# Norms, transposes and routers by token tile, and eight weight buffers in the first expert layer

**Profile.** How to read it: one execution, slowest core, us unless ns; L and a number is a source line. 1 busy time by engine, 2 the same in 40 slices (tenths; PEclk the granted TensorE clock), 3 DMA queues, 4 the chain that set the end, 5 groups by cost and what they waited for, 6 DMA issues and landing times.

```text
span 2275.0 us, 29091 instructions
## 1 busy us (share of the span) xinstructions
PE 1985.2 (87%) x12678; PEld 1041.8 (46%) x12678; DVE 732.9 (32%) x1446; ACT 256.8 (11%) x445; POOL 75.8 (3%) x50
## 2 busy tenths in 40 slices
PE   7988977666667678799999886999999999999988
PEld 5778942222222146477777554434334333233322
DVE  4585443233333356410433473101102111121102
ACT  3231101111111114301000000000000000000000
POOL 0042100000000000000000020000000000000000
PEclk9999978778887789999999996999999999999999
DMA  6201158999999952143432002999999999999995
GB/s 251 84 6 40 40 224 376 430 430 431 430 431 430 391 213 111 50 176 126 185 148 111 1 1 83 432 429 427 399 404 384 419 430 431 431 417 429 431 430 251
DMA packets 50981, 645.10 MB, mean 284 GB/s; under 512 B 8193, under 2 KB 10497, under 8 KB 12065
## 3 DMA queue, kind: packets, MB, share of 16 engines
q1 hardware_dynamic: 50848, 643.17, 67.4%
HBM read 642.10 MB, written 1.05 MB: 283 GB/s over the span
## 4 chain that ended last, share of the span: by engine, by line
PE 73%; DMA 13%; DVE 9%; issue 3%; ACT 2%; SPq 0%; POOLq 0%; POOL 0%; DVEq 0%; ACTq 0%
PE ps L813 71%; DMA slot<-in_moe_w_up 12%; DVE xn L2240 1%; PE ps L1408 1%; DVE hT L2244 1%; DVE dense_part L3294 1%; DVE xn L2281 1%; DVE x_sb L2247 0%; DVE hT L2240 0%; DVE sca L2240 0%; DVE xn L2244 0%; PE ps L972 0%; PE ps L1526 0%; ACT part L1853 0%; DVE hq L2240 0%
## 5 line engine op out<-in xcount | busy, mean ns | idle before, releaser
L813 PE MATMUL ps<-slot,xgT 128*32 128x512 f32 (+2 forms) x2368 | 406.2, 668 | 79.3 <-issue 41.2
L813 PE MATMUL ps<-hT,slot 128*128 128x256 f32 (+1 forms) x1408 | 311.0, 383 | 3.2 <-DVE hT L2244 3.2
L813 PEld LDWEIGHTS ps<-hT,slot 128*128 128x128 f32 (+1 forms) x1408 | 268.4, 191 | 47.0 <-issue 4.9
L813 PEld LDWEIGHTS ps<-slot,xgT 128*32 128x32 f32 (+2 forms) x2368 | 129.9, 132 | 347.1 <-issue 334.6
L813 PE MATMUL ps<-slot,xgh 128*64 128x512 f32 x1120 | 256.9, 601 | 8.5 <-DMA slot<-in_moe_w_up 6.3
L813 PE MATMUL ps<-slot,hTs 128*64 128x512 f32 (+2 forms) x1232 | 253.5, 595 | 0.9 <-DVE hTs L2781 0.9
L813 PEld LDWEIGHTS ps<-slot,hTs 128*64 128x64 f32 (+2 forms) x1232 | 80.4, 132 | 166.6 <-issue 166.6
L813 PEld LDWEIGHTS ps<-slot,xgh 128*64 128x64 f32 x1120 | 77.1, 137 | 150.6 <-issue 142.9
L813 PE MATMUL ps<-slot,hT 128*128 128x512 f32 (+1 forms) x320 | 138.0, 588 | 4.7 <-ACT hT L1853 3.6
L1853 ACT ACTIVATE sgx<-ps 64x512 f32<-64x512 f32 (+2 forms) x56 | 33.2, 593 | 733.0 <-PE ps L813 733.0
L813 PE MATMUL ps<-slot,hTq 128*32 128x512 f32 x512 | 93.1, 862 | 26.1 <-issue 25.7
(11 more groups left out here) (402 smaller groups left out, 1741.5 us busy)
## 6 DMA issues: line engine op xcount, KB each, us to landing
slot<-in_moe_w_gate SPq DMA_DIRECT2D x88, 2048.0 KB, 15.2
slot<-in_moe_w_up SPq DMA_DIRECT2D x88, 2048.0 KB, 18.1
slot<-in_moe_w_down SPq DMA_DIRECT2D x88, 2048.0 KB, 18.5
slot<-in_dffn_w_gate SPq DMA_DIRECT2D x7, 2048.0 KB, 7.7
slot<-in_dffn_w_up SPq DMA_DIRECT2D x7, 2048.0 KB, 12.5
slot<-in_dffn_w_down SPq DMA_DIRECT2D x7, 2048.0 KB, 7.8
slot<-in_w_in_tiles SPq DMA_DIRECT2D x6, 2048.0 KB, 8.5
slot<-in_att_w_in SPq DMA_DIRECT2D x3, 2048.0 KB, 11.7
```

The lines of the kernel that those rows point to most:

```text
L813: return nc.tensor.matmul(o, l, r, start=start, stop=stop)
```

**Timings so far.**

| what | value |
|---|---|
| time, median of 3 runs (lowest, highest) | 2277.67 us (2273.79, 2278.80) |
| profiled execution, its own time | 2276.74 us |
| its span | 2275.0 us |
| TensorE matmuls busy | 1985.2 us (87%) |
| VectorE busy | 732.9 us (32%) |
| ScalarE busy | 256.8 us (11%) |
| moved by DMA, mean rate | 645.10 MB, 284 GB/s |
| stretch 371 to 763 us (first expert layer) | TensorE busy 268.21 us of 392, granted clock 0.81, 430 GB/s |
| stretch 958 to 969 us (norm of the dense layer) | TensorE busy 4.67 us of 11 |
| stretch 1262 to 1272 us (norm of the SSM layer) | TensorE busy 3.94 us of 10 |
| stretch 1381 to 1391 us (norm of the second expert layer) | TensorE busy 3.74 us of 10 |
| stretch 1422 to 1838 us (second expert layer) | TensorE busy 415.36 us of 416, 414 GB/s |

**Task.**

```python
def _rms_norm(x, gain):
    xf = x.astype(jnp.float32)
    y = xf * lax.rsqrt(jnp.mean(xf * xf, axis=-1, keepdims=True) + EPS)
    return (y * gain.astype(jnp.float32)).astype(x.dtype)

# first block
h = rmsnorm(x, ln1_w)
p = h @ w_in
mix = concat(rwkv7_mixer(p[:RWKV_COLS]), gla_mixer(p[RWKV_COLS:]))
x = x + mix @ w_out
x = x + hier_moe(rmsnorm(x, ln2_w))       # 4 groups of 8 experts, width 512, top 2 of a token's group
x = rmsnorm(x, ln_f_w)
# second block
x = x + attention(rms_norm(x, att_norm)) @ w_out     # stick-breaking and latent heads
x = x + (silu(xn @ w_gate) * (xn @ w_up)) @ w_down   # xn = rms_norm(x, dffn_norm), width 3584
x = x + s5_glu(rms_norm(x, ssm_norm) @ w_in)
x = x + moe(rms_norm(x, moe_norm))        # 8 experts, width 3584, top 2
# an expert: (silu(xb @ w_gate[e]) * (xb @ w_up[e])) @ w_down[e]
```

**Modification.** All six norms go by tile and by half row: `sum_squares(t, c)` follows each addition to `x_sb`, tile 0 is scaled and released while tile 1 is still added up, the transposes and the copies to `hT` go by tile (four blocks of 128 columns in one bank instead of two blocks of both tiles), and both routers project, and find their top two, by tile. The attention's output projection goes by tile first, then by half row. The first expert layer gets slots 6 and 7, which hold gate and up of its last expert; of its first loads, up of expert 0 and gate and up of expert 1 are issued while the RWKV part ends. To make room, buffers that only the second expert layer uses share memory with others, and the scratch memory of the dynamic DMA is set to 8192.

```diff
+        slot += [sb(f"slot{i}", [P, KT, FC], stack=ffn) for i in (6, 7)]
+        hact_ = hact[:, :, :, :].rearrange("p a b c -> p (a b c)")
+        gq, uq = hact_[0:QUART, 0:FC], hact_[0:QUART, FC:2 * FC]
...
+        def weight_slot(e, j):
+            return 6 + j if e == N_E1 - 1 and j < 2 else 3 * (e % 2) + j
...
+            sp.wait_ge(s_filled, S_.at["rw1_h"] + 2)
+            weight(0, 1, u1)
+            sp.wait_ge(v_filled, V.at["rw1_o"] + 2)
+            weight(1, 0, g1)
+            weight(1, 1, u1)
             sp.wait_ge(mixed, 2)
             sp.wait_ge(wout_filled, 4)
             sp.dma_start(wr[:, :, 0:36], a["wr1"].rearrange("(t p) n -> p t n", p=P)).then_inc(router_in, 16)
-            for e in range(N_E1):
-                s = 3 * (e % 2)
-                if e >= 2:
-                    sp.wait_ge(gate_read, e - 1)
-                sp.dma_start(flat_slot(s), g1[e]).then_inc(slot_in[s], 16)
...
+            weight(0, 0, g1)
+            weight(0, 2, d1)
+            weight(1, 2, d1)
+            weight(N_E1 - 1, 0, g1)
+            weight(N_E1 - 1, 1, u1)
+            for e in range(2, N_E1):
+                if e < N_E1 - 1:
                     sp.wait_ge(gate_read, e - 1)
+                    weight(e, 0, g1)
                     sp.wait_ge(gu_read, e - 1)
+                    weight(e, 1, u1)
+                sp.wait_ge(down_read, e - 1)
+                weight(e, 2, d1)
...
-            def turn(n):
-                for j in range(4):
-                    b = V.claim(pe, n + j)
-                    for k in range(2):
-                        for t in range(TT):
...
+            def turn(name, t):
+                pe.wait_ge(normed, TT * NORMS.index(name) + t + 1)
+                for j in range(2):
+                    b = V.claim(pe, V.at[name] + 2 * t + j)
+                    for q in range(4):
+                        c = (4 * j + q) * P
+                        last = nc.tensor.transpose(b[:, q * P:q * P + P], xn[:, t, c:c + P], ident)
                     last.then_inc(V.filled, 1)
...
             def out_proj(names, n):
-                for c, name in enumerate(names):
-                    w = arrived(pe, name)
-                    for t in range(TT):
-                        project(V.claim(pe, n + 2 * c + t)[:, :], w, t, 0, 512).then_inc(V.filled, 1)
+                for t in range(TT):
+                    for c, name in enumerate(names):
+                        project(V.claim(pe, n + 2 * t + c)[:, :], arrived(pe, name), t, 0, 512).then_inc(V.filled, 1)
...
-            pe.wait_ge(normed, 2)
-            turn(V.at["ln2"])
-            V.landed(pe, V.at["ln2"] + 3)
+            turn_both("ln2")
             pe.wait_ge(router_in, 16)
-            b = V.claim(pe, V.at["route1"])
             for t in range(TT):
-                last = project(b[:, t * 36:t * 36 + 36], wr, t, 0, 36)
-            last.then_inc(V.filled, 1)
+                turned("ln2", t)
+                project(V.claim(pe, V.at["route1"] + t)[:, 0:36], wr, t, 0, 36).then_inc(V.filled, 1)
...
+            def sum_squares(t, c):
+                cols = slice(c * 512, c * 512 + 512)
                 own.settle()
+                own(vec.tensor_tensor_reduce(out=xn[:, t, cols], in0=x_sb[:, t, cols], in1=x_sb[:, t, cols], scale=1.0,
+                                             scalar=0.0, op0=ALU.mult, op1=ALU.add,
+                                             accum_out=st[:, 2 * t + c:2 * t + c + 1]))
...
+            def scale(name, t):
+                rooted_(f"{name}{t}")
+                do(vec.reciprocal(st[:, 84 + t:85 + t], st[:, 6 + t:7 + t]))
+                signal(ts(xn[:, t, :], x_sb[:, t, :], st[:, 84 + t:85 + t], ALU.mult), normed,
+                       TT * NORMS.index(name) + t + 1)
+
+            def turned(name, t, j):
+                b = V.take(dve, V.at[name] + 2 * t + j)
+                tt(hT[:, 4 * j:4 * j + 4, t * P:t * P + P], b[:, :].rearrange("p (k c) -> p k c", k=4),
+                   spread(pcol(name, 4 * j, 4), P), ALU.mult).then_inc(V.emptied, 1)
+
+            def first_normed(name):
+                mean(name, 0)
+                scale(name, 0)
+
+            def last_normed(name):
+                mean(name, 1)
+                turned(name, 0, 0)
+                scale(name, 1)
+                turned(name, 0, 1)
+                turned(name, 1, 0)
+                turned(name, 1, 1)
```

More of the change, by code:

```diff
@@ L366, in block_kernel @@
         router_in = sem("router_in")
-        slot_in = [sem(f"slot_in{i}") for i in range(6)]
+        slot_in = [sem(f"slot_in{i}") for i in range(8)]
         v_filled, v_emptied = sem("v_filled"), sem("v_emptied")
@@ L524, in block_kernel, with weight_load @@
         moe1_use = list(uses)
-        uses = [u + N_E1 // 2 for u in uses]
+        moe1_use += [0, 0]
+        uses = [u + N_E1 // 2 - (i in (3, 4)) for i, u in enumerate(uses)]
+        def weight_slot(e, j):
+            return 6 + j if e == N_E1 - 1 and j < 2 else 3 * (e % 2) + j
+        def weight_load(e, j):
+            return 16 * (moe1_use[weight_slot(e, j)] + (1 if weight_slot(e, j) > 5 else e // 2 + 1))
         for n, i in (("a3", 0), ("a0", 1), ("a1", 2), ("a2", 3), ("p0", 4), ("p1", 5)):
@@ L676, in block_kernel @@
         win = lambda i: a["w_in_tiles"][i]
-        ROOTS = ["ln1", "gla", "kk", "gn0", "gn1", "ln2", "halves", "lat", "heads", "dffn", "ssm", "moe"]
+        by_tile_ = lambda *names: [f"{n}{t}" for n in names for t in range(TT)]
+        ROOTS = by_tile_("ln1") + ["gla", "kk"] + by_tile_("gn", "ln2", "halves") + ["lat", "heads"] + \
+            by_tile_("dffn", "ssm", "moe")
         NORMS = ["ln1", "ln2", "att", "dffn", "ssm", "moe"]
@@ L730, in _, with weight @@
             g1, u1, d1 = a["moe_w_gate"], a["moe_w_up"], a["moe_w_down"]
+            def weight(e, j, src):
+                i = weight_slot(e, j)
+                sp.dma_start(flat_slot(i), src[e]).then_inc(slot_in[i], 16)
+            sp.wait_ge(s_filled, S_.at["rw1_h"] + 2)
[3 more added lines that the diff above has]
+            weight(1, 1, u1)
             sp.wait_ge(mixed, 2)
@@ L1185, in out_proj, with expert_hidden @@
             def out_proj(names, n):
-                for c, name in enumerate(names):
-                    w = arrived(pe, name)
-                    for t in range(TT):
-                        project(V.claim(pe, n + 2 * c + t)[:, :], w, t, 0, 512).then_inc(V.filled, 1)
-            def expert_hidden(parity, loaded, hid, vn, blocks):
+                for t in range(TT):
+                    for c, name in enumerate(names):
+                        project(V.claim(pe, n + 2 * t + c)[:, :], arrived(pe, name), t, 0, 512).then_inc(V.filled, 1)
+            def expert_hidden(parity, loaded, hid, vn, blocks, at=None):
                 vf, ve, vp = hid
-                gate, up = slot[3 * parity:3 * parity + 2]
-                pe.wait_ge(slot_in[3 * parity], 16 * loaded[0])
-                pe.wait_ge(slot_in[3 * parity + 1], 16 * loaded[1])
+                i = 3 * parity if at is None else at
+                gate, up = slot[i:i + 2]
+                pe.wait_ge(slot_in[i], 16 * loaded[0])
+                pe.wait_ge(slot_in[i + 1], 16 * loaded[1])
                 for f in blocks:
@@ L1217, in expert_down, with expert, hidden @@
                         last.then_inc(sf, 1)
-            def expert(parity, loaded, hid, out_, vn, sn):
-                expert_hidden(parity, loaded, hid, vn, range(4))
+            def expert(parity, loaded, hid, out_, vn, sn, at=None):
+                expert_hidden(parity, loaded, hid, vn, range(4), at)
                 expert_down(parity, loaded, hid, out_, vn, sn)
             def dense(x):
-                with pe.Fori(0, x.count * x.nfc // 2) as i:
+                hid, out_ = (x.hid_filled, x.hid_emptied, 0), (x.out_filled, x.out_emptied, 0)
+                pairs = x.count * x.nfc // 2
+                whole = pairs - 1 if x is moe1 else pairs
+                with pe.Fori(0, whole) as i:
                     for s in range(2):
                         k = [x.used[3 * s + j] + i + 1 for j in range(3)]
-                        expert(s, k, (x.hid_filled, x.hid_emptied, 0), (x.out_filled, x.out_emptied, 0),
-                               8 * i + 4 * s + 4, 8 * i + 4 * s + 4)
+                        expert(s, k, hid, out_, 8 * i + 4 * s + 4, 8 * i + 4 * s + 4)
+                if x is moe1:
+                    n = 8 * whole + 4
+                    expert(0, [x.used[j] + pairs for j in range(3)], hid, out_, n, n)
+                    expert(1, [1, 1, x.used[5] + pairs], hid, out_, n + 4, n + 4, 6)
             def gathered(x):
-                def hidden(bank, b, half, parity, arrived_):
-                    j = 3 * parity + half
+                def hidden(bank, b, half, parity, arrived_, at=None):
+                    j = (3 * parity if at is None else at) + half
                     pe.wait_ge(slot_in[j], 16 * arrived_)
@@ L1306, in one @@
```

(156 more changed lines are left out.)

98 lines of the change are left out of this document (42 added, 56 removed).

**Forecast.** Bounds: the serial stretch between layers, where TensorE waits for a norm, and the first expert layer's weight stream. 7.5 + 2.4 + 1.5 + 3 + 4.2 + 4.2 + 6.5 = 29.3 us, less about 2, gave 2250 us, range 2238 to 2262.

**Outcome.** Run time went down by 1.0%.

The changed kernel takes 2253.34 us in the median of 4 runs (2253.04 to 2258.38), the kernel before 2278.24 beside it: 24.9 us less, a ratio of 0.9899 with a 95% interval of 0.9879 to 0.9919. The profiled execution took 2253.04 us, with a span of 2251.3 us, 23.7 less than before.

What follows compares the result with a forecast made beforehand.

Steps and rivals of the forecast that it cites:

- The serial stretch of a norm: First expert layer, last addition to x until last hT write: 9.2 us would become 4.9, saving 4.2 us.
- 7.5 us up to the first expert: First expert layer's norm and router: 4.2 us from the norm plus about 3.3 from overlap of tile 0's router work.
- 6.5 forecast: Second router: 6.5 us saved, with its 7.0 us of matmuls halved on the path.
- the new stretch: First expert layer's norm after its last addition: tile 1's second half, mean, hT, scaling and transposes, 4.9 us in all.
- the forecast overlap: First expert layer's router: tile 0's matmuls and top-two steps overlap tile 1's work, worth about 3.3 us.
- The first norm: Gap at the kernel's first norm: 1.5 us saved.
- The attention's norm: Gap at the norm of the attention layer: 3 us saved.
- 2 us set aside for overlaps that don't come out: Whole kernel: about 2 us taken off the summed saving for overlaps not coming out fully.
- The slots: End of first expert layer: two added slots take two loads off, but only the last expert's 2.4 us wait goes.
- give nothing themselves: First expert layer: reading the first expert's gate starts the remaining stream, so early loads only make room for two added slots.
- The sum: Whole kernel: seven savings summed to 29.3 us, less about 2 us; predicted time 2250 us.
- The way to a slower time: Second expert layer, over 850 us, loses 4% through lower clock or worse interleaving: about 2285 us; slower given 0.02.

**Why the time fell by 24.9 us, and where the prediction was right or wrong.**

The main cause is that the norms, transposes and routers go by token tile. With that part alone, the weight loads as before, the kernel took 2259.8 us against 2276.9: 17.1 of the 24.9 us. With the slots and the early loads alone it took 2270.3 us: 6.5. The two add up to 23.6. The 95% intervals, 13.9 to 21.4 us and 5.5 to 10.9, don't overlap. (Both kernels also have the shared buffers and the smaller scratch memory, whose own effect was not measured.) A norm's work for tile 0 now runs while TensorE projects tile 1, and only half a row's squares, one scaling and tile 1's transposes are left behind the last addition: in the first expert layer the router's first matmul starts 3.8 us behind that addition, where it was 9.2. Four such stretches, of the two routers, the dense layer and the SSM layer, are together 22.6 us shorter in the trace.

**The serial stretch of a norm, 4.2 us saved each, and 7.5 us up to the first expert: right.** The first expert's first matmul comes 6.8 us sooner and the first slot is reloaded 7.4 us sooner, both measured from the mixer's last output projection; the dense layer's norm and the SSM layer's give 4.5 us each, and the second router 6.2 against 6.5 forecast. The prediction's own sum has a slip: the terms that it lists for the new stretch (0.8, 0.25, 0.7, 0.9 and 1.4 us) add up to 4.05 us and not to 4.9, so that they give 5.1 us saved instead of 4.2. Up to the routers' first matmuls 5.4 and 5.0 us were saved. As the second expert layer's first load waits for that routing, the whole layer of over 850 us moved forward with it.

**Within a router only part of the forecast overlap came.** The prediction had tile 0's router matmuls and top-two steps run beside tile 1's norm, worth 3.3 us. The matmuls don't: the program puts tile 1's transposes ahead of them in TensorE's stream (`turn_both`, then the router of both tiles), so both tiles' router matmuls run behind (6.05 and 6.64 us, against 5.37 and 7.01). Tile 0's top-two steps do run beside tile 1's router matmuls: from their end to the first expert it takes 8.8 us instead of 10.8. The rest came from the copies to `hT`, which all went under the transposes and these matmuls. The three parts of the 6.8 us at the first router are 5.4 saved ahead of its matmuls, 0.7 lost in them and 2.1 saved behind.

**The first norm, 1.5 us forecast, gave nothing and cost 3.4.** No projection runs there that could cover tile 0's work, since x arrives in one load, and by tile VectorE has more and shorter steps; the first projection starts at 16.15 us instead of 14.91. Its 120 matmuls then took 35.65 us instead of 33.50, all of it in the first 48 (12.89 instead of 10.74). That this is due to the split isn't shown: with the slots and early loads alone, and the norms as before, the 120 took 35.09 us. Of the 3.4 us, 3.0 came back within the RWKV part, where the same 758 matmuls took 24.46 us instead of 26.01, with a granted clock of 1.00 instead of 0.93. That is most likely luck: with the norms by tile and the weight loads as before they took 26.01 us again, and so they did in the kernel with throw-away transposes (26.00).

**The attention's norm, 3 us forecast, cost 0.5.** The squares of both tiles are summed behind the last scatter either way, and VectorE does them in series, so only 0.9 us are saved up to the first projection (12.8 us against 13.6 from the last scatter). That projection then began at half clock. Stretches of the kernel before, then of the kernel after: us, then busy time of PE, PEld, DVE, ACT and POOL, granted clock, DMA share and GB/s.

```profile
819.80:824.00 4.20, 4.15 (x12) 2.39 (x13) 0.00 (x0) 0.00 (x0) 0.00 (x0) 1.00 0.96 394
```

```profile
807.30:811.00 3.70, 3.70 (x11) 2.78 (x12) 3.06 (x5) 0.00 (x0) 0.00 (x0) 0.50 1.01 434
811.00:815.00 4.00, 4.00 (x11) 2.07 (x10) 0.33 (x1) 0.00 (x0) 0.00 (x0) 0.82 0.80 279
```

Before, the matmuls behind the norm start with 2.4 GHz granted (1.00); after, with 1.2 GHz (0.50), and 1.4 us are lost: 64 matmuls take 19.71 us instead of 18.35. With this norm and the first one put back for both tiles at once they took 18.32 us again, and the kernel 2254.1 us, the same within the noise.

**The step that was off: the 4.5 us of these two norms, and 2 us set aside for overlaps that don't come out, were too hopeful, as the durations of TensorE's groups were carried over unchanged.** They change with the clock. Four groups lost 5.6 us together: 2.2 behind the first norm, 1.4 behind the attention's, 0.5 in the SSM projection (16.76 us instead of 16.27) and 1.6 in the 64 matmuls that end the SSM layer, which took 29.32 us instead of 27.75, with a granted clock of 0.65 in their first 4.6 us where it had been 1.00. What moved the clock in this last group, which doesn't stand right behind a norm, isn't shown. That the clock sets such durations, and not late weights, is shown by the kernel in which TensorE does throw-away transposes in the gaps of the norms: five groups of matmuls got shorter, the SSM projection to 14.10 us, and the kernel took 2247.7 us. (The two routers' matmuls didn't, and there the granted clock stayed at 0.55 and 0.50.) Stretches of the SSM projection, of the kernel before, of the kernel after, and of the one with throw-away transposes:

```profile
1271.70:1275.60 3.90, 3.87 (x9) 3.12 (x10) 0.00 (x0) 0.00 (x0) 0.00 (x0) 0.50 0.00 0
```

```profile
1254.10:1258.00 3.90, 3.86 (x9) 3.15 (x10) 0.00 (x0) 0.00 (x0) 0.00 (x0) 0.50 0.00 0
1258.00:1262.00 4.00, 4.00 (x16) 3.36 (x16) 0.00 (x0) 0.00 (x0) 0.00 (x0) 0.80 0.00 0
```

```profile
1251.30:1255.20 3.90, 3.90 (x18) 3.46 (x19) 0.00 (x0) 0.00 (x0) 0.00 (x0) 1.00 0.00 0
```

In 3.9 us 18 matmuls are started instead of 9. So this projection ran slowly before the change too; here the transposes win what the kernel before never had. The Trainium skill says in "TensorE: Matmul & The Clock Gate", section "What's actually happening", that an idle TensorE goes to 1.2 GHz, and that how many matmuls run slow at a start varies from run to run. The traces agree with the first: 0.50 is granted behind the SSM norm's gap. With the second they agree in part: in the middle of the RWKV part the same 758 matmuls took 24.46 or 26.01 us, with 1.00 and 0.93 granted, in the changed kernel and in the one with its weight loads as before, which have the same work up to there.

**The slots, 2.4 us forecast for a wait removed at the last expert: the mechanism was right, the term was too small.** In the traces the layer is 2.9 us shorter, from first reload to last scatter, with eight slots than with six where the norms go by tile, and 3.9 where they don't; but the medians differ by 6.4 and 6.5 us, and for the slots alone the interval is 5.5 to 10.9. In the first pair of traces 2.8 us more is the clock in the RWKV part, ahead of any early load; in the second 2.4 us more lie ahead of the first reload, 1.5 of them in the first expert's gate matmuls (5.23 us instead of 6.75, with 0.72 granted instead of 0.54). In both the clock explains most of it, and no run ties that clock to the slots; why the medians differ by as much stays open. That the loads begun early "give nothing themselves" was not tested, as six slots with early loads were not run. That they make room for the added slots is shown, and without them the slots do harm: with eight slots and all eight loads issued at 310 us, they last past the first expert and delay the stream, and the kernel took 2266.5 us, 13.2 more than the changed one.

**The sum** came out close (27.3 us forecast, 24.9 measured) in part by luck, since errors oppose each other: the norms were put at 26.9 us and gave 17.1 by the medians, the slots at 2.4 and gave about 6.5. The stretches say where. The four that carry the gain were put at 22.4 us and gave 22.6. The first norm and the attention's were put at 4.5 us and cost 3.9, and the group that ends the SSM layer cost 1.5 more. Against that stand 3.0 us of a faster RWKV part, which was not forecast and is most likely luck. The way to a slower time, a second expert layer that loses 4%, did not come about: from its first load of an up weight to the end it took 863.9 us against 865.4.

**What to carry to other kernels.**

Put a reduction that ends a layer, and what follows it, behind each tile of the last projection, where TensorE's work covers it; where nothing runs beside it, as at the kernel's start or behind a common barrier, the same split only adds steps. When a gap of TensorE is shortened, don't take the matmuls behind it at their old duration: look at the granted clock of the first microseconds, and try to fill the gap with throw-away work, then look again whether the clock rose: behind the routers' gaps six transposes didn't raise it. Extra buffers for the last consumer paid here, in a stream bound by loads, only when they were filled before the stream's starting moment; otherwise their loads stood ahead of what was needed first.

**What the runs showed of the hardware.**

- Eighteen and fourteen transposes whose results nobody reads, and six in each of six gaps, made the kernel 5.6 us shorter by the medians (2253.3 to 2247.7), or 4.6 when each is reckoned from the kernel before beside it.
- Six transposes don't raise the clock behind every gap: behind the SSM norm the granted clock went from 0.50 to 1.00 and the projection from 16.76 to 14.10 us, but the matmuls of the two routers kept 0.55 and 0.50, and their time (6.07 and 6.64 us, against 6.05 and 6.64).
- The same work came at two paces in different kernels' traces: 758 matmuls of the RWKV part took 24.46 us in three, each with 1.00 granted, and 26.00 or 26.01 us in four, each with 0.93.
- At 16 us the granted clock reads 1.00 in the kernel after, yet 10 matmuls were started in 3.9 us where the kernel before started 23 in its first 5.1. With the slots and early loads alone, and the norms as before, 16 were started in 5.1 us, again with 1.00 granted. So early in a trace the record of the clock didn't show what the durations do.
